# Identity products on the tensor engine around the transposes of two norms

## The chip, the cores and the metric

The kernel runs on one core of a Trainium2 chip. The metric is the device time of one execution in microseconds (us). TensorE (PE in the profile, with PEld for its weight loads) multiplies, VectorE (DVE) and ScalarE (ACT) work on what it leaves in PSUM, GpSimd (POOL) adds and moves rows, SyncE (SP) issues the loads of the weights.

## The reference, cut to what matters

A decoder trunk of two layers over 256 tokens of 1024 features, in float32. Layer 0 mixes tokens by a gated linear recurrence and then runs a dense feed-forward; layer 1 mixes them by dilated attention over shared keys and values and then runs two of eight experts for each token. Each part starts with an RMS norm of the residual stream.

```
def rms_norm(x, g):
    xf = x.astype(jnp.float32)
    y = xf * lax.rsqrt(jnp.mean(xf * xf, axis=-1, keepdims=True) + EPS)
    return (y * g.astype(jnp.float32)).astype(x.dtype)
...
hn = rms_norm(h, ffn_norm[layer])
h = h + swiglu(hn, ffn_w_gate[i], ffn_w_up[i], ffn_w_down[i])
...
keys, values = shared_kv(h, kv_norm, w_kv, pos)
hn = rms_norm(h, attn_norm[layer])
h = h + dilated_mixer(hn, dil_w_q[j], dil_w_out[j], keys, values, pos)
```

Nothing of this is changed. The two norms that matter here are the one in front of the feed-forward (norm 1) and the pair in front of attention (norm 2, two gains over the same stream).

## The kernel before, in words

Each engine runs a program of its own, written out by hand in the order in which it is to run, and the engines meet at semaphores. All weights are streamed: SP loads 1 MB tiles, ACT rounds a tile to a high part (L933), DVE subtracts to get the low part (L1216), and PE makes each product from three passes (L551, L552, L553). Such a pass reads fp32r operands. A plain float32 product, such as L610, stands in the trace as two matmuls.

The stages follow each other: recurrence, its output rows, norm 1, feed-forward, norm 2, attention, its output rows, norm 3, router, experts, final norm. At the end of a stage the output rows lie in four banks of PSUM (banks 0 to 3, two for each half of the tokens). A norm then runs in this way:

- `residual` (L1238): DVE adds the banks to the stream h, two pieces for each half of the tokens (L1247). The first half of the tokens is done early, since PE finishes its rows first.
- `inverse_norm` (L918 to L920): ACT squares, sums, and takes the reciprocal root.
- `scale_norm` (L1219): DVE multiplies the stream by that root and the gain, in pieces of 512 columns (L1227).
- `transposed_norm` (L538): PE waits for each piece and transposes it in four blocks against the identity (L543), into one bank for each piece. Norm 1 has four pieces, in banks 4 to 7; norm 2 has eight, in banks 4 to 7 and 0 to 3.
- `hi_norm` (L935): ACT copies each transposed piece as the high part (L939).
- `lo_norm` (L1230): DVE subtracts to get the low part (L1235). Its pieces are queued on DVE behind all pieces of `scale_norm`.
- PE waits for all low parts at once and starts the first product of the next stage.

The transposes of norm 1 are called at L679, those of norm 2 at L707. What stands before each call is the last of the output rows (L676 and L704).

Of the kernel before, what the change touches and what calls it, by code (L numbers as in the profile page):

```python
# [35 lines left out]
P = 128  # L36
# [148 lines left out]
def trunk_kernel(nc, t, out):  # L185
    with ExitStack() as ctx:
# [40 lines left out]
        def bank(b, n=512):  # L227
            return ps[:, 512 * b:512 * b + n]
# [6 lines left out]
        def cc(name):  # L235
            a, b = CONSTS[name]
            return cst[:, a:b]
# [5 lines left out]
        ident, eps, one = cc("ident"), cc("eps"), cc("one")  # L243
# [291 lines left out]
        def _(pe):  # L535
            mm = nc.tensor.matmul

            def transposed_norm(n):  # L538

                for x, (dst, src, tt, q, b) in enumerate(NORM_PARTS[n]):  # L540
                    pe.wait_ge(hn_ready[n], x + 1)
                    for k in range(4):
                        last = nc.tensor.transpose(bank(b)[:, k * P:(k + 1) * P], src[:, tt, (4 * q + k) * P:(4 * q + k + 1) * P], ident)  # L543
                        if k == 3:
                            last.then_inc(hn_transposed[n], 1)
                        elif n == 0 and k < 2 and tt == 0:
                            last.then_inc(weights_used, 1)
# [46 lines left out]

            pe.wait_ge(consts_in, 16)
            transposed_norm(0)
            pe.wait_ge(hT_ready[0], 2 * TT)
            def head_states(p):
# [77 lines left out]
            output_rows([rows2, hg_rows(3)], first_done=proj_out[0])  # L676


            transposed_norm(1)  # L679

            def ff_down(i, n, t=0, per=0, buf=0):

                take_load(n, t, per)
                pe.wait_ge(ff_act, i + 1)
                return n, lambda w, k, tt: act_ff_hl[:, buf, w, k, tt * P:(tt + 1) * P]
# [18 lines left out]
            output_rows([ff_down(FF_PAIRS - 1, AT - 1, buf=1)], first_done=ff_sum)  # L704


            transposed_norm(2)  # L707
            pe.wait_ge(hT_ready[2], 4 * TT)
            def head_group(g, more):
# [92 lines left out]
            for tt in range(TT):  # L802
                for k in range(KT):
                    last = mm(bank(0)[:, tt * NEXP:(tt + 1) * NEXP], hT_router[:, k, tt * P:(tt + 1) * P], router[:, k, :],  # L804
                              start=(k == 0), stop=(k == KT - 1))
# [974 lines left out]
```

## Time and profile before

| | us |
|---|---|
| median of 3 runs | 1645.53 |
| lowest and highest run | 1645.16, 1649.49 |
| the profiled execution, own time | 1645.22 |
| its span, first to last instruction | 1643.4 |
| PE busy | 1585.3 (96%) |
| DVE busy | 1323.1 (81%) |
| ACT busy | 1009.5 (61%) |
| mean granted clock of TensorE | 0.988 |

The span is what the trace covers; the own time holds 1.8 us more around it. A granted clock of 1.00 is the full 2.4 GHz, 0.50 is 1.2 GHz. The busy time of PE counts modelled ends of pipelined matmuls, so the distance from one start to the next is the better measure of its pace.

### The profile page before, as it was taken

To read this page: it belongs to the slowest core of one execution; us is meant where nothing else is said; L and a number is where in the kernel's file an instruction comes from. 1 tells how busy PE (TensorE), PEld (TensorE's weight loads), DVE (VectorE), ACT (ScalarE), POOL (GpSimd) and SP (SyncE) were. 2 spreads that over 40 slices of the span, in tenths; PEclk is the share of its full clock that TensorE was granted. 3 is DMA by queue.
4 is the path that set the end of the run, shared out by engine and by line. 5 is a ranking of instruction groups with operands and counts; after the bars stand their busy time and mean duration, and the time that the engine had idled before them with its cause. 6 is when DMAs were issued, how large, how long until landed. Compare 5 with 4: busy or idle time off the path is not lost.

```text
span 1643.4 us, 24745 instructions
## 1 busy us (share of the span) xinstructions
PE 1585.3 (96%) x9332; PEld 1377.9 (84%) x9332; DVE 1323.1 (81%) x1211; ACT 1009.5 (61%) x844; POOL 88.6 (5%) x43
## 2 busy tenths in 40 slices
PE   6998999989999998899999999999999999999997
PEld 6996999979999896788888888888888888888886
DVE  5786555579889885688898988888988888988887
ACT  5565443443443444477777777777777777777775
POOL 0000000003214130000000000000000000000000
PEclk9999999999999998799999999999999999999999
DMA  7353555536234236589999999999999999999992
GB/s 284 115 196 122 205 195 188 211 135 231 97 134 162 93 129 257 217 340 377 386 383 377 381 363 370 391 375 375 390 361 376 389 369 374 384 362 373 411 372 101
DMA packets 66236, 466.33 MB, mean 284 GB/s; under 512 B 7409, under 2 KB 7665, under 8 KB 11153
## 3 DMA queue, kind: packets, MB, share of 16 engines
q1 hardware_dynamic: 64224, 458.80, 71.8%
q0 software_dynamic: 1968, 6.95, 1.6%
q8 instruction: 28, 0.46, 0.1%
q14 instruction: 16, 0.12, 0.0%
HBM read 459.43 MB, written 6.29 MB: 283 GB/s over the span
## 4 chain that ended last, share of the span: by engine, by line
PE 60%; issue 33%; POOL 4%; DVE 1%; DMA 1%; ACT 0%; SPq 0%; POOLq 0%; DVEq 0%
PE ps L551 19%; PE ps L552 19%; PE ps L553 19%; POOL arena L1699 4%; PE ps L852 1%; DMA gain<-in_gains 1%; PE ps L804 0%; PE ps L840 0%; PE ps L742 0%; PE ps L897 0%; DVE split L1216 0%; PE ps L543 0%; SPq L433 0%; DVE arena L1422 0%; PE ps L820 0%
## 5 line engine op out<-in xcount | busy, mean ns | idle before, releaser
L1216 DVE TENSOR_TENSOR split<-raw,split 128x2048 fp32r<-128x2048 f32 x373 | 860.9, 2313 | 171.7 <-ACT split L933 168.3
L933 ACT CAST split<-raw 128x2048 fp32r<-128x2048 f32 x373 | 712.5, 1911 | 286.2 <-PE ps L553 285.1
L551 PE MATMUL ps<-split,frarena 128*128 128x512 f32 (+1 forms) x1656 | 633.6, 383 | 3.3 <-DVE frarena L1352 2.0
L553 PE MATMUL ps<-split,frarena 128*128 128x512 f32 (+1 forms) x1656 | 626.8, 379 | 0.0
L552 PE MATMUL ps<-split,frarena 128*128 128x512 f32 (+1 forms) x1656 | 626.7, 378 | 0.0
L551 PEld LDWEIGHTS ps<-split,frarena 128*128 128x128 f32 x1656 | 311.1, 188 | 61.4 <-DVE split L1216 2.2
L553 PEld LDWEIGHTS ps<-split,frarena 128*128 128x128 f32 x1656 | 311.0, 188 | 60.4
L552 PEld LDWEIGHTS ps<-split,frarena 128*128 128x128 f32 x1656 | 311.3, 188 | 56.9
L551 PE MATMUL ps<-hT,split 128*128 128x256 f32 x672 | 189.1, 281 | 7.9 <-DVE hT L1235 6.5
L552 PE MATMUL ps<-hT,split 128*128 128x256 f32 x672 | 187.7, 279 | 0.0
L553 PE MATMUL ps<-hT,split 128*128 128x256 f32 x672 | 187.7, 279 | 0.0
L551 PEld LDWEIGHTS ps<-hT,split 128*128 128x128 f32 x672 | 128.1, 191 | 10.5 <-DVE hT L1235 7.1
L552 PEld LDWEIGHTS ps<-hT,split 128*128 128x128 f32 x672 | 127.6, 190 | 0.4
L553 PEld LDWEIGHTS ps<-hT,split 128*128 128x128 f32 x672 | 127.5, 190 | 0.0
L1216 DVE TENSOR_TENSOR split<-cst,split 128x2048 fp32r<-128x2048 f32 x40 | 91.6, 2290 | 14.6 <-ACT split L933 14.2
L1699 POOL TENSOR_TENSOR arena<-arena 128x512 f32<-128x512 f32 x20 | 67.9, 3397 | 529.9 <-DVE arena L1422 529.9
L933 ACT CAST split<-cst 128x2048 fp32r<-128x2048 f32 x40 | 76.3, 1909 | 10.7 <-PE ps L553 10.7
L1422 DVE TENSOR_TENSOR arena<-ps,cst 32x512 f32<-32x512 f32 x96 | 66.0, 687 | 6.8 <-POOL arena L1699 5.6
L1156 ACT CAST frarena<-ps 128x384 fp32r<-128x384 f32 x56 | 26.9, 480 | 63.5 <-PE ps L852 63.5
L551 PE MATMUL ps<-frarena,split 128*128 128x256 f32 x192 | 54.9, 286 | 4.4 <-DVE frarena L1235 4.1
L552 PE MATMUL ps<-frarena,split 128*128 128x256 f32 x192 | 54.4, 283 | 0.0
L553 PE MATMUL ps<-frarena,split 128*128 128x256 f32 x192 | 54.3, 283 | 0.0
(212 smaller groups left out, 1208.4 us busy)
## 6 DMA issues: line engine op xcount, KB each, us to landing
raw<-in_moe_w_gate SPq DMA_DIRECT2D x96, 1024.0 KB, 6.8
raw<-in_moe_w_up SPq DMA_DIRECT2D x96, 1024.0 KB, 6.9
raw<-in_moe_w_down SPq DMA_DIRECT2D x88, 1024.0 KB, 7.1
raw<-in_w_kv SPq DMA_DIRECT2D x24, 1024.0 KB, 6.0
raw<-in_hgrn_w_in SPq DMA_DIRECT2D x16, 1024.0 KB, 6.1
cst<-in_moe_w_up SPq DMA_DIRECT2D x16, 1024.0 KB, 6.9
cst<-in_moe_w_down SPq DMA_DIRECT2D x16, 1024.0 KB, 5.9
raw<-in_dil_w_q SPq DMA_DIRECT2D x12, 1024.0 KB, 8.5
```

Source lines behind the costliest of these rows:

```text
L551: mm(out, stationary(0), moving(0), start=start, stop=False, **more)
L552: mm(out, stationary(0), moving(1), start=False, stop=False, **more)
L553: return mm(out, stationary(1), moving(0), start=False, stop=stop, **more)
L852: last = nc.tensor.transpose(bank(4)[:, f * CAP:(f + 1) * CAP], act_e[0:CAP, f * P:(f + 1) * P], ident[0:CAP, 0:CAP])
L933: nc.scalar.copy(split[:, SPLIT_OF[n], 0, :], raw_of(n)).then_inc(hi_ready, 1)
L1156: nc.scalar.copy(actT[:, c % 2, 0, :, 0:CAP], bank(4)[:, 0:4 * CAP].rearrange("p (a b) -> p a b", a=4)).then_inc(actT_hi, 1)
L1216: v.tensor_tensor(split[:, s, 1, :], raw_of(n), split[:, s, 0, :].bitcast(F32), ALU.subtract).then_inc(split_ready, 1)
L1422: last = v.tensor_tensor(rot[b:b + 32], src[a:a + 32], two(sin[a:a + 32, :]), ALU.mult)
L1699: nc.gpsimd.tensor_tensor(buf, buf, rot, ALU.add).then_inc(rope_done, 1)
```

## The change

A helper issues plain float32 products of the identity with itself into the first 128 columns of a bank. Eight go into bank 7 ahead of the transposes of norm 1, five into bank 0 behind them, and eight into bank 7 ahead of the transposes of norm 2. They wait for nothing and signal nothing, and nothing reads what they write before it is written anew. Nothing is put behind the transposes of norm 2.

```diff
+            def keep_busy(b, times):
+
+                for _ in range(times):
+                    mm(bank(b)[:, 0:P], ident, ident, start=True, stop=True)
+
...
             output_rows([rows2, hg_rows(3)], first_done=proj_out[0])
 
 
+            keep_busy(7, 8)
             transposed_norm(1)
+            keep_busy(0, 5)
 
...
             output_rows([ff_down(FF_PAIRS - 1, AT - 1, buf=1)], first_done=ff_sum)
 
 
+            keep_busy(7, 8)
             transposed_norm(2)
```

## Rows read from the trace of the kernel before

**Rows 1.** The page: busy time, share of the span, instructions of each engine.
```profile
PE 1585.3 (96%) x9332; PEld 1377.9 (84%) x9332; DVE 1323.1 (81%) x1211; ACT 1009.5 (61%) x844; POOL 88.6 (5%) x43
```
**Rows 2.** The timeline of PE around norm 1: start, length, engine, line, count, idle before.
```profile
154.53 0.39 PE L552 MATMUL ps<-split,frarena 128*128 128x512 f32 x1
154.76 0.40 PE L553 MATMUL ps<-split,frarena 128*128 128x512 f32 x1
157.20 1.32 PE L543 MATMUL ps<-cst,hn 128*128 128x128 f32 x8 [2.04 <-DVE hn L1227]
159.07 1.32 PE L543 MATMUL ps<-cst,hn 128*128 128x128 f32 x8 [0.55 <-DVE hn L1227]
162.12 0.38 PE L551 MATMUL ps<-hT,split 128*128 128x256 f32 x1 [1.73 <-DVE hT L1235]
162.34 0.28 PE L552 MATMUL ps<-hT,split 128*128 128x256 f32 x1
162.46 0.29 PE L553 MATMUL ps<-hT,split 128*128 128x256 f32 x1
```
**Rows 3.** The timeline of PE around norm 2.
```profile
342.36 0.40 PE L553 MATMUL ps<-split,frarena 128*128 128x512 f32 x1
...
344.80 1.32 PE L543 MATMUL ps<-cst,hn 128*128 128x128 f32 x8 [2.04 <-DVE hn L1227]
...
348.78 1.32 PE L543 MATMUL ps<-cst,arena 128*128 128x128 f32 x8
354.22 0.38 PE L551 MATMUL ps<-frarena,split 128*128 128x256 f32 x1 [4.12 <-DVE frarena L1235]
```
**Rows 4.** Stretches of norm 1: PE, PEld, DVE, ACT, POOL busy, granted clock, DMA.
```profile
154.00:156.00 2.00, 1.16 (x6) 0.60 (x4) 0.80 (x2) 0.00 (x0) 0.00 (x0) 1.00 0.00 0
156.00:158.00 2.00, 0.79 (x5) 0.56 (x6) 1.81 (x3) 1.44 (x3) 0.00 (x0) 1.00 0.00 0
158.00:160.00 2.00, 1.45 (x10) 0.97 (x10) 1.74 (x3) 1.40 (x4) 0.00 (x0) 1.00 0.00 0
160.00:162.00 2.00, 0.39 (x4) 0.15 (x2) 2.00 (x4) 1.92 (x3) 0.00 (x0) 1.00 0.00 0
162.00:164.00 2.00, 1.88 (x16) 1.88 (x17) 1.23 (x2) 1.98 (x2) 0.00 (x0) 1.00 0.00 0
```
**Rows 5.** The same view of the stretches behind the transposes of norm 2.
```profile
352.00:354.00 2.00, 0.00 (x0) 0.00 (x0) 2.00 (x4) 2.00 (x2) 0.00 (x0) 1.00 0.00 0
354.00:356.00 2.00, 1.78 (x10) 1.78 (x11) 2.00 (x2) 0.31 (x1) 0.00 (x0) 0.70 0.00 0
356.00:358.00 2.00, 2.00 (x12) 2.00 (x11) 0.36 (x1) 0.00 (x0) 0.00 (x0) 0.50 0.00 0
358.00:360.00 2.00, 2.00 (x18) 2.00 (x18) 0.00 (x0) 0.00 (x0) 0.00 (x0) 0.95 0.00 0
```
**Rows 6.** The timeline of PE: first and last product at the low clock, first behind.
```profile
354.80 0.40 PE L552 MATMUL ps<-frarena,split 128*128 128x256 f32 x1
...
357.98 0.39 PE L552 MATMUL ps<-frarena,split 128*128 128x256 f32 x1
358.20 0.29 PE L553 MATMUL ps<-frarena,split 128*128 128x256 f32 x1
```
**Rows 7.** The timeline of PE: a plain float32 128x128 product, four of them.
```profile
44.22 1.06 PE L610 MATMUL ps<-arena 128*128 128x128 f32 x8
```
**Rows 8.** The timeline of PE at norm 3: transposes behind a wait, at the low clock.
```profile
653.34 3.68 PE L543 MATMUL ps<-cst,hn 128*128 128x128 f32 x16 [3.69 <-DVE hn L1227]
```
**Rows 9.** The timeline of PE in the last group of attention, behind a wait.
```profile
620.42 2.28 PE L742 MATMUL ps<-cst,gain 128*128 128x128 f32 x12 [2.74 <-DVE gain L1455]
```
**Rows 10.** The stretches around it, as in rows 4.
```profile
620.00:621.00 1.00, 0.58 (x5) 0.58 (x6) 0.96 (x3) 1.00 (x5) 0.00 (x0) 1.00 0.02 8
621.00:622.00 1.00, 1.00 (x7) 0.91 (x6) 0.93 (x5) 0.55 (x2) 0.00 (x0) 0.52 0.00 0
```
**Rows 11.** The timelines of ACT and DVE in norm 1: last pieces of each step.
```profile
158.26 1.41 DVE L1227 SCALAR_TENSOR_TENSOR hn<-h,rstd,gain 128x512 f32<-128x512 f32 x2 [0.45 <-ACT rstd L920]
159.59 2.48 DVE L1235 TENSOR_TENSOR hT<-ps,hT 128x512 fp32r<-128x512 f32 x4
...
159.76 1.25 ACT L939 CAST hT<-ps 128x512 fp32r<-128x512 f32 x2 [0.57 <-PE ps L543]
```
**Rows 12.** The timelines of ACT and DVE in norm 2: last pieces of each step.
```profile
349.47 1.25 ACT L939 CAST frarena<-ps 128x512 fp32r<-128x512 f32 x2
...
352.89 1.27 DVE L1235 TENSOR_TENSOR frarena<-ps,frarena 128x512 fp32r<-128x512 f32 x2
```

## The prediction, on record before the changed kernel was run

> **What bounds the kernel now.** I read the page first: PE is busy for 96% of the span and no other engine for more than 81% [rows 1]. So the time is the time of PE's products, plus the few places where PE stands still, plus the places where its clock is low. The change speaks to the last two at norm 1 and norm 2. The timeline of PE therefore came next, to see how long PE waits there and for whom, then the stretches with the granted clock, to see what such a wait does to the products behind it, and last the timelines of ACT and DVE, to see how much slack the transposes have.
>
> At norm 1, PE waits 2.04 us for the first normalised piece, 0.55 us for the third, and 1.73 us for the low parts, each time for DVE [rows 2]. At norm 2 it waits 2.04 us ahead of the transposes and 4.12 us behind them, again for DVE [rows 3]. These waits are set by DVE's chain of residual, scaling and low parts, and no identity product makes DVE faster. All that filler on PE can do is keep the clock up. So the question is where the clock falls in this trace, and whether the filler stands in front of such a fall.
>
> It does not fall at norm 1. All stretches from 154 to 164 us have a granted clock of 1.00 [rows 4], and the second and third product behind the norm start 0.12 us apart [rows 2]. It falls once at norm 2, but behind the transposes: 1.00 until 354, then 0.70, 0.50, and 0.95 [rows 5]. That fall comes at the end of the 4.12 us wait. The other two falls also stand right behind a wait: the one in attention behind 2.74 us [rows 9, 10], and at norm 3 the transposes behind 3.69 us run 3.68 us for sixteen [rows 8], where four batches of eight at full clock took 1.32 us each [rows 2, 3].
>
> **The change part by part.** The price of one identity product comes from the nearest row, a plain float32 128x128 product. Four of them are eight matmuls in 1.06 us [rows 7]; with 0.28 us for the length of the last (that of a short product [rows 2]), (1.06 - 0.28) / 7 = 0.11 us from start to start. I take that, since it is the same type and shape in the same two matmuls. The other end is the pace of transposes at the low clock, 3.68 / 16 = 0.23 us [rows 8], for the case that the loading of the identity is not hidden beside the product. Transposes at full clock lie between, at 1.32 / 8 = 0.165 us [rows 2]. Below 0.11 us there is nothing to win, as these products stand in waits.
>
> *Eight ahead of the transposes of norm 1.* They are 16 matmuls. The last product of the output rows starts at 154.76 and its like are 0.23 us apart [rows 2], so the first identity product starts at 154.99. The last starts 15 x 0.11 = 1.7 us later, at 156.7, and ends at 157.0. The transposes are not released before 157.20 [rows 2]. Cost: nothing, hidden by DVE's residual and scaling, with 0.2 us left. If that cover is too short, the transposes start late; of that the second batch takes back the 0.55 us for which PE waited before it [rows 2], and ACT's last copy of norm 1 ends at 159.76 + 1.25 = 161.01 while DVE comes to the last low part at about 159.59 + 3 x 0.6 = 161.4 [rows 11], another 0.4 us. So 0.95 us of lateness is free.
>
> *Five behind the transposes of norm 1.* Ten matmuls from 160.39 (159.07 + 1.32) take 9 x 0.11 + 0.28 = 1.3 us, so they end at 161.7, with 0.4 us left before DVE's last low part lets the first product of the feed-forward go at 162.12 [rows 2]. Cost: nothing. Here there is no further slack: each 0.1 us of overrun is 0.1 us of the end.
>
> *Eight ahead of the transposes of norm 2.* From 342.36 + 0.23 = 342.6 to 344.3 and 344.6 with the last one's length, against 344.80 [rows 3]. Cost: nothing. The slack behind is larger: ACT's last copy ends at 350.72 and DVE only comes to the last low part at about 352.89 + 0.6 = 353.5 [rows 12], since its low parts are queued behind all eight scalings. So 2.8 us of lateness is free.
>
> *What they give.* The clock at norm 1 is 1.00 already [rows 4], so the thirteen products there have nothing to win in this execution. The eight at norm 2 stand ahead of transposes that also run at full clock (1.32 us a batch [rows 3]). The one fall that a filler could win back is at 354.8, and the change puts nothing into the 4.12 us ahead of it. What that fall costs: the products from 354.80 to 357.98 are 15 distances of 0.212 us [rows 6] instead of 0.12 [rows 2], so 15 x 0.09 = 1.4 us, and it stays.
>
> The first products behind both norms start 0.22 us apart instead of 0.12 [rows 2]; the wait for the low parts stays in front of them, so I count no gain there.
>
> The Trainium skill has a rule on these transposes. On the page "TensorE: Matmul & The Clock Gate", in "Part 4: PE-mode transpose", it says that transposes do not count as work that raises or holds the engine's clock in the way in which products do. By that rule PE would be at rest for all of the 7 us from 155.16 to 162.12 at norm 1, the clock would be low there, and the filler would lift it. The trace of this execution disagrees: 1.00 throughout [rows 4].
>
> **Sum.** 0 + 0 + 0 - 0 against the profiled execution's own 1645.22 us gives 1645.2 us. The median of the runs shown is 0.3 us above that, so the profiled execution stands for them.
>
> **The rivals.** *The clock holds at the start of attention (1643.8 us).* If what decides the fall at 354.8 reaches back past the transposes, the eight products ahead of them could hold the clock, and the 1.4 us comes back: 1645.2 - 1.4. For it speaks that the clock did not fall at once in the wait but near its end [rows 3, 5]. Against it: 5.3 us of transposes lie between the filler and the wait, and elsewhere a wait of 2.74 us was enough [rows 9, 10].
>
> *The clock does fall at norm 1, in other executions (1643.8 us).* One profiled execution shows one course. If the clock is near its fall there and most executions of before have lost about the same 1.4 us at norm 1, the filler takes it back. For it: the waits of 2.04 and 1.73 us are not far below 2.74 us. Against it: 1.00 in all rows of norm 1 [rows 4], and the profiled execution is no faster than the lowest run (1645.16), as it would be if the others paid a fall that it was spared. This is also how the skill's rule above would show itself.
>
> *The filler is longer than the waits (slower, 1646.5 us).* If each matmul takes p us from start to start, the second group overruns from 10 p = 1.7, that is p = 0.17, and the first costs from 16 p = 2.05 + 0.95, p = 0.19. At p = 0.23 the first costs 3.7 - 3.0 = 0.7, the second 2.3 - 1.7 = 0.6, the third nothing (1.6 us late against 2.8 free): +1.3 us. For it: transposes against the same identity run at 0.165, near the point from which it decides, and small matmuls behind a wait start slowly. Against it: the row of the same shape shows 0.11 [rows 7], and p would have to be twice that.
>
> **How the numbers follow.** No change: 0.60, with 1644.7 to 1646.0 as its own range. Clock held in front of attention: 0.12. Clock won at norm 1: 0.13. Filler too long: 0.12. Something not seen here, such as one more fall of the clock in attention (+1.4 us): 0.03. The predicted time is that of the likeliest, 1645.2. The range goes from 1643.5, below both gains of 1.4 us, to 1648.0, above the filler's bound with another 1.4 us for a fall. What this kernel's timing can tell from no change is 0.3%, or 4.9 us. All cases lie inside that: both gains together give 2.8 us, and the filler would need 26 p - 4.7 + 16 p - 4.9 = 4.9, p = 0.35 us, above all that the rows show. So within 0.3%: 0.96, faster 0.02, slower 0.02.
>
> **What would show it.** In the profile after, PE's timeline should show 16, 10 and 16 matmuls of the new line at 0.11 us each, the transposes released again by DVE and about 2.4 us behind the last product of the rows, and the first product of the feed-forward 7.4 us behind that last start, as before. Behind norm 2 the stretches should again show the clock at 0.50 for some 3 us, behind the same wait of about 4.1 us. The forecast is wrong if that fall is gone, if the rows of norm 1 hold a wait of the transposes for PE itself, or if the time leaves the range.

## The result, and the profile after

The kernel after takes 1641.11 us as the median of 14 runs (1638.07 to 1645.28). The kernel before, run beside it on the same chip, takes 1645.23 (14 runs, 1641.66 to 1649.81). The ratio is 0.9973, with a 95% interval of 0.9961 to 0.9984. That is 4.1 us by the medians and 4.4 by the ratio: just inside the 0.3% that the prediction took as its bound for no change, but with an interval that lies clear of 1. The forecast was 1645.2, and the measured median lies 2.4 us below the range. The profiled execution of after took 1639.06 us, with a span of 1637.2, 6.2 us shorter than that of before.

The page of after gives the busy times (share of the span, instructions):

```profile
PE 1584.1 (97%) x9374; PEld 1376.5 (84%) x9374; DVE 1323.4 (81%) x1211; ACT 1009.8 (62%) x844; POOL 88.6 (5%) x43
```

Against [rows 1], PE has 42 more matmuls and as many more weight loads: the 21 products, two of each for one product. Its busy time is 1.2 us lower all the same; less of its work ran at the low clock, as the stretches further down show.

I went to the places of the change first. PE's timeline of after at norm 1, then at norm 2 (start, length, line, operation, count, and in brackets the idle time before it with what ended it; L541 are the products, L548 the transposes, L556 the first pass of a product):

```profile
154.32 1.95 PE L541 MATMUL ps<-cst 128*128 128x128 f32 x16
156.52 1.32 PE L548 MATMUL ps<-cst,hn 128*128 128x128 f32 x8 [0.26 <-DVE hn L1235]
158.40 1.32 PE L548 MATMUL ps<-cst,hn 128*128 128x128 f32 x8 [0.55 <-DVE hn L1235]
159.55 1.28 PE L541 MATMUL ps<-cst 128*128 128x128 f32 x10
161.45 0.38 PE L556 MATMUL ps<-hT,split 128*128 128x256 f32 x1 [0.62 <-DVE hT L1243]
...
342.65 1.95 PE L541 MATMUL ps<-cst 128*128 128x128 f32 x16
344.85 1.32 PE L548 MATMUL ps<-cst,hn 128*128 128x128 f32 x8 [0.26 <-DVE hn L1235]
348.83 1.32 PE L548 MATMUL ps<-cst,arena 128*128 128x128 f32 x8
354.28 0.58 PE L556 MATMUL ps<-frarena,split 128*128 128x256 f32 x1 [4.13 <-DVE frarena L1243]
```

The products lie inside the waits of [rows 2, 3]. The waits are still ended by DVE, and they have only become shorter on PE's side. The first product of the feed-forward starts 7.4 us behind the last product of the rows, as before. Behind norm 2 the wait of 4.1 us and the fall of the clock stand as in [rows 5]. The stretches of after there (PE, PEld, DVE, ACT, POOL busy with counts, granted clock, DMA share, GB/s):

```profile
352.00:354.00 2.00, 0.00 (x0) 0.00 (x0) 2.00 (x4) 2.00 (x2) 0.00 (x0) 0.99 0.00 0
354.00:356.00 2.00, 1.72 (x8) 1.73 (x9) 2.00 (x2) 0.36 (x1) 0.00 (x0) 0.50 0.00 0
356.00:358.00 2.00, 2.00 (x13) 2.00 (x13) 0.42 (x1) 0.00 (x0) 0.00 (x0) 0.65 0.00 0
```

So at both places the profile is as forecast, and nothing is won there. (In what follows a gain is always a norm's weight vector, a load of 0.5 MB from in_gains; what is won in time is called a saving.) From the first product of the experts on (680.61 us in before, 674.42 in after) both executions take 962.8 us. The 6.2 us lie in front of that, and 5.8 of them behind 627 us, at norm 3 and the router, where no line was changed. The scalings of norm 3 on DVE and the transposes behind them on PE, in after:

```profile
650.91 2.87 DVE L1235 SCALAR_TENSOR_TENSOR hn<-h,rstd,gain 128x512 f32<-128x512 f32 x4 [0.32 <-DMA gain<-in_gains]
651.72 2.77 PE L548 MATMUL ps<-cst,hn 128*128 128x128 f32 x16 [2.45 <-DVE hn L1235]
```

And DVE's scalings in before:

```profile
652.53 2.74 DVE L1227 SCALAR_TENSOR_TENSOR hn<-h,rstd,gain 128x512 f32<-128x512 f32 x4 [1.56 <-DMA gain<-in_gains]
```

DVE waits for a gain that SP loads: 1.56 us in before, 0.32 in after. PE's wait ahead of the transposes is 3.69 [rows 8] against 2.45. The clock follows. The stretches of before over router and gather:

```profile
655.00:659.00 4.00, 3.33 (x17) 2.92 (x15) 0.27 (x1) 3.19 (x5) 0.00 (x0) 0.50 1.02 418
...
671.00:675.00 4.00, 3.24 (x16) 3.24 (x17) 3.79 (x14) 0.00 (x0) 1.11 (x1) 0.50 0.99 399
675.00:679.00 4.00, 4.00 (x21) 4.00 (x21) 1.81 (x8) 0.48 (x1) 0.00 (x0) 0.50 0.72 258
```

The same of after:

```profile
655.00:659.00 4.00, 3.83 (x29) 3.84 (x30) 2.06 (x1) 1.91 (x2) 0.00 (x0) 0.85 1.03 423
...
671.00:675.00 4.00, 2.76 (x21) 2.51 (x21) 2.23 (x10) 0.96 (x2) 0.00 (x0) 0.95 0.59 231
```

In before the clock is low from 651.8 to 679.1 without a break, in after from 657.8 to 671.4. From the first transpose of norm 3 to the first product of the experts it is 680.61 - 653.34 = 27.27 us in before and 674.42 - 651.72 = 22.70 in after. That is 4.57 us of the 6.19. Another 1.24 is the shorter wait for the gain. The rest, 0.38, stood already ahead of norm 3.

Why did the gain come earlier? SP's own timeline (DMA issues, with the time that SP spent on them), before:

```profile
638.31 0.43 SPq L433 DMA_DIRECT2D raw<-in_moe_w_gate  x1
638.79 1.88 SPq L433 DMA_DIRECT2D raw<-in_moe_w_up  x1
640.72 0.93 SPq L466 DMA_DIRECT2D gain<-in_gains  x2
```

and after:

```profile
637.93 0.43 SPq L433 DMA_DIRECT2D raw<-in_moe_w_gate  x1
638.41 0.79 SPq L433 DMA_DIRECT2D raw<-in_moe_w_up  x1
639.25 1.00 SPq L466 DMA_DIRECT2D gain<-in_gains  x2
```

One issue of a weight tile takes 1.88 us instead of 0.79, and the first of the two gains, that of norm 3, is issued 1.5 us later. It would be easy to stop there, but the queue in front of the gain was late already. SP issues four tiles of 1 MB one behind the other, the first at 637.47 us in before and at 637.09 in after, and the gains behind them. The DMA view of that first tile (KB, and us from issue to landing), before and then after:

```profile
raw<-in_moe_w_up SPq DMA_DIRECT2D x1, 1024.0 KB, 6.2
raw<-in_moe_w_up SPq DMA_DIRECT2D x1, 1024.0 KB, 4.9
```

In both executions the other three tiles land some 2.5 us apart behind it, and the gain 1.3 us behind the last of them. So the gain is late by as much as the first tile is; the long issue adds nothing to that.

The DMA view of before has one more thing in this moment, the stretch 638 to 640, while that tile was on its way: a packet on queue 8, which fetches instructions (packets, MB, share of 16 engines):

```profile
q8 instruction: 1, 0.02, 5.4%
```

In after this packet lies between 630 and 632, well ahead of these loads. In the whole execution there are 28 such packets before and 29 after. The 42 matmuls and 42 weight loads have made PE's program longer, and it would follow that the place has moved at which its next block of instructions is fetched. The experiments put that to the test.

### The profile page after: what moved, and what is told of

Same layout as the page of the kernel before. It is cut to its first block, busy times and chain, and to the rows that moved or that the text cites. A ratio compares the mean times of both kernels' runs of the same rounds, so it can differ in the third digit from the quotient of the medians.

```text
span 1637.2 us, 24829 instructions
## 1 busy us (share of the span) xinstructions
PE 1584.1 (97%) x9374; PEld 1376.5 (84%) x9374; DVE 1323.4 (81%) x1211; ACT 1009.8 (62%) x844; POOL 88.6 (5%) x43
## 4 chain that ended last, share of the span: by engine, by line
PE 61%; issue 33%; POOL 4%; DVE 1%; ACT 0%; POOLq 0%; DVEq 0%
PE ps L556 20%; PE ps L558 19%; PE ps L557 19%; POOL arena L1707 4%; PE ps L860 1%; PE ps L848 0%; PE ps L750 0%; PE ps L812 0%; PE ps L905 0%; ACT hn L926 0%; DVE arena L1430 0%; PE ps L828 0%; PE ps L765 0%; PE ps L740 0%; DVE split L1224 0%
## 5 line engine op out<-in xcount | busy, mean ns | idle before, releaser
L556 PE MATMUL ps<-split,frarena 128*128 128x512 f32 (+1 forms) x1656 | 633.6, 383 | 3.3 <-DVE frarena L1360 2.0
L556 PEld LDWEIGHTS ps<-split,frarena 128*128 128x128 f32 x1656 | 311.1, 188 | 61.3 <-DVE split L1224 2.3
L556 PE MATMUL ps<-hT,split 128*128 128x256 f32 x672 | 189.1, 281 | 6.8 <-DVE hT L1243 5.3
L556 PEld LDWEIGHTS ps<-hT,split 128*128 128x128 f32 x672 | 128.0, 191 | 9.4 <-DVE hT L1243 5.9
L1164 ACT CAST frarena<-ps 128x384 fp32r<-128x384 f32 x56 | 26.9, 481 | 63.5 <-PE ps L860 63.5
L556 PE MATMUL ps<-frarena,split 128*128 128x256 f32 x192 | 54.7, 285 | 4.6 <-DVE frarena L1243 4.1
```

The source lines that it names most:

```text
L556: mm(out, stationary(0), moving(0), start=start, stop=False, **more)
L1164: nc.scalar.copy(actT[:, c % 2, 0, :, 0:CAP], bank(4)[:, 0:4 * CAP].rearrange("p (a b) -> p a b", a=4)).then_inc(actT_hi, 1)
```

## The experiments

Theory A is that the products act where they stand, through the clock at norm 1 and norm 2. Its rival is called E in the expectations below: the products act by being there at all, since a longer PE program moves the fetch away from SP's loads. (Some expectations say that the fetch falls on SP's issue of the gain; as shown above, what it delays is the tile ahead.) B, C, D and F stand for scatter between runs, for any work in the waits, for a favoured place in the comparison, and for a chance row in the first profile. Ratios are against before on the same chip, with the 95% interval.

**After again, and its parts.** `e1_after` is the kernel after. The others, run beside it:

```diff
--- after
+++ e2_norm1
-            keep_busy(7, 8)
             transposed_norm(2)
--- after
+++ e3_norm2
-            keep_busy(7, 8)
             transposed_norm(1)
-            keep_busy(0, 5)
--- after
+++ e4_few (products of 8 columns; 7, 4 and 7 of them)
-                    mm(bank(b)[:, 0:P], ident, ident, start=True, stop=True)
+                    mm(bank(b)[:, 0:NEXP], ident, ident[:, 0:NEXP], start=True, stop=True)
```

> The changed kernel again, unchanged. Theory A (the clock of TensorE falls at norm 1 or norm 2 in many executions of the kernel before, though not at norm 1 in the one that was profiled, and the identity products prevent it): 2.5 to 5 us faster than before, as in the first comparison. Theory B (scatter: the two profiles differ by 5.8 us behind 627 us, where nothing was changed, by the moment at which the clock falls at norm 3 and by when a gain lands; the change itself is worth 0 to 1 us): between 1.5 us faster and 1.5 us slower. Theory C (what counts is that PE has any work in these waits, not how much it does to the clock): as A.

> Only the products around the transposes of norm 1 (eight ahead, five behind), none at norm 2. Theory A: most of the gain, 2 to 4 us faster than before, since 16 transposes at norm 1 stand between two waits and the stage behind is bound by PE from 163 to 342 us. Theory B: no difference beyond 1.5 us.

> Only the eight products ahead of the transposes of norm 2. Theory A: 0 to 1 us faster, since the 4.1 us wait behind the transposes stays and the clock falls there in any case; its profile, with nothing added at norm 1, should show in one more execution whether the clock falls between 154 and 166 us. Theory B: no difference beyond 1.5 us.

> The three groups stand where they stand in the changed kernel and take about as long, but each product has 8 columns instead of 128 (seven, four and seven products, 0.15 us for each of their matmuls by the row of the router's products). In the trace of before the clock stayed at 0.50 through 7 us of such products of 8 columns at the router. Theory A: no gain, within 1 us of before, and in some profile the clock falls at norm 1. Theory C: the whole gain, as the changed kernel. Theory B: no difference beyond 1.5 us.

| | median | ratio | interval |
|---|---|---|---|
| e1_after | 1640.68 | 0.9978 | 0.9966 to 0.9991 |
| e2_norm1 | 1642.09 | 0.9980 | 0.9967 to 0.9993 |
| e3_norm2 | 1642.61 | 0.9981 | 0.9971 to 0.9991 |
| e4_few | 1641.56 | 0.9981 | 0.9971 to 0.9991 |

Each part alone gives what the whole gives, even where the products are small. That is not a sum of parts. In e4_few the small products don't even hold the clock at norm 1, as its stretches show:

```profile
159.00:162.00 3.00, 3.00 (x15) 2.87 (x14) 2.57 (x5) 2.30 (x3) 0.00 (x0) 0.50 0.00 0
162.00:165.00 3.00, 3.00 (x15) 3.00 (x15) 2.29 (x1) 2.97 (x3) 0.00 (x0) 0.50 0.00 0
```

and yet it is 0.9981. Theory A cannot carry the saving, and no interval reaches 1, which speaks against the scatter of B.

**Products somewhere else, and the gain earlier.** `p1_before` and `p2_before_look` are the kernel before. `p3_pad` and `p5_pad1` put products behind the transposes of norm 0 (at 12.6 us in p3's trace, some 630 us ahead of the gain), and none at norms 1 and 2. `g1_gain` adds no product; SP issues the gains for norm 3 and the final norm after three of the seven expert tiles. `g1b_gain` and `s0_gain` are the same kernel on further chips, `g2_gain_after` is after with this edit.

```diff
--- before
+++ p3_pad (p5_pad1: one instead of ten)
             transposed_norm(0)
+            for _ in range(10):
+                mm(bank(0)[:, 0:NEXP], ident, ident[:, 0:NEXP], start=True, stop=True)
--- before
+++ g1_gain
-            load_moe(0, range(RAWS), MOE)
+            load_moe(0, range(3), MOE)
             sp.wait_ge(o_evac, GROUPS * UNITS + 1)
             load_gain(4, 0)
             load_gain(5, 1)
+            load_moe(0, range(3, RAWS), MOE)
```

> The kernel before, unchanged, in the place of a changed one, since all four edits so far came out about 3 us faster, the one with few columns too. Theory D (the comparison favours whatever stands in that place): 2 to 4 us faster than before. Theory E (the kernel before has a cost of its own that each edit of PE's program removes): within 1 us of before, and its profile shows again what the first profile of before had and the five others did not: DVE waits some 1.5 us for a gain at norm 3, PE waits 3.7 us ahead of those transposes, and the stage from there to the experts takes 27 us instead of 23 to 25. Theory F (that row was chance): within 1 us, and the wait for the gain is 0.3 us as in the others.

> One more look at the kernel before, for its profile: theory E has the wait of 1.5 us for the gain at norm 3 again, theory F has 0.3 us. Whether the clock falls between 154 and 168 us is read from it too (theory A: in some executions).

> The kernel before with ten products of 8 columns behind the transposes of norm 0, where PE waits 4.7 us at the low clock in any case, and nothing at norm 1 and norm 2. It adds about as many instructions to PE's program, ahead of all that the change touches. Theory E in the form that more instructions shift PE's program: 2 to 4 us faster. Theory A and a cost that sits at norm 1 and norm 2: no difference beyond 1 us.

> The kernel before with one product of 8 columns behind the transposes of norm 0 instead of ten: two matmuls and their weight loads. If it counts that PE's program has been lengthened at all: 3 us faster. If it counts when the fetch of instructions between 636 and 644 us falls, as theory E has it, so short an insertion leaves it on SP's issue: within 1 us of before, with the wait of 1.5 us for the gain and PE's 3.7 us ahead of the transposes of norm 3 in its profile.

> The kernel before with the two gains for norm 3 and the final norm issued by SP ahead of the last four of seven expert tiles instead of behind them, so that the gain lands some 5 us earlier. If the wait for the gain (1.5 us in the profile of before) and the fall of the clock that follows it make the difference, as theory E has it: 2 to 4.5 us faster, with no products added, and PE waits 2.1 us ahead of the transposes of norm 3. If the gain is not what counts: within 1 us.

> The kernel before with the gains for norm 3 issued early, again, as the partner of the next one. Theory E (the gain lands late in the kernel before because a fetch of 16 KB of instructions falls on SP's issue of it): 3 to 4.5 us faster than before, as the first time.

> The changed kernel with the gains issued early in the same way. What this one is faster than the one above is what the identity products do for the clock at norm 1 and norm 2. Theory A in its small form (the clock falls at norm 1 in most executions, but mostly while PE waits anyhow, and at norm 2 it costs nothing): 0.5 to 1.5 us. If the products were the source of the whole gain: 3 us or more. If they do nothing: 0.

> The kernel before with the gains for norm 3 issued early, as partner of the next three on the same chip: 4 to 6 us faster than before.

| | median | ratio | interval |
|---|---|---|---|
| p1_before | 1645.56 | 0.9998 | 0.9989 to 1.0007 |
| p2_before_look | 1647.23 (one run) | | |
| p3_pad | 1641.51 | 0.9975 | 0.9963 to 0.9987 |
| p5_pad1 | 1645.37 | 1.0006 | 0.9997 to 1.0015 |
| g1_gain | 1641.35 | 0.9979 | 0.9966 to 0.9991 |
| g1b_gain (5 runs) | 1638.86 | 0.9964 | 0.9951 to 0.9976 |
| s0_gain | 1642.72 | 0.9982 | 0.9970 to 0.9993 |
| g2_gain_after | 1640.66 | 0.9986 | 0.9971 to 1.0001 |

Ten products of 8 columns far from any norm in question give the whole saving, with nothing added to the waits of norms 1 and 2, so C falls. One gives nothing. Moving the gain's issue and adding no product gives it too (s0 3.4 us by the medians, where 4 to 6 were expected). The kernel before in the place of a changed one gives nothing (p1), and its long wait for the gain came again in p1 and p2, so D and F fall. The two together don't give more: g2 was expected 0.5 to 1.5 us below g1b, beside it on the same chip, and its median lies 1.8 above. Its interval just takes in 1; four of its twelve runs took 1647 to 1649 us, and none of g1b's five did. So the saving is a matter of when the gain for norm 3 lands and not of the clock at norms 1 and 2.

The fetch moves with the length of PE's program, as E needs it. With so many matmuls put in ahead of it (the kernels of the last group among them), it starts within these stretches, of which single executions take one part or another:

| matmuls added | kernels | fetch, us |
|---|---|---|
| 0 | before, p1, p2, g1, g1b, s0 | 638 to 642 |
| 2, 10 | p5, s2 | 636 to 638, 640 to 642 |
| 16 | e3 | 636 to 638 |
| 20, 26, 32 | p3, e2, s1 | 632 to 636 |
| 36, 42 | e4, after, e1, g2 | 630 to 632 |
| 52, 94 | s3, x1 | 628 to 630 |

In all eight profiles of the first two lines of this table the fetch starts 1.1 to 3.6 us behind the issue of the first of the four tiles. There that tile lands 6.1 to 7.6 us after its issue; in the other ten profiles, with no fetch on it, it is 4.7 to 4.9. The first tile of p1 and g1, with the fetch, and of p3, without:

```profile
raw<-in_moe_w_up SPq DMA_DIRECT2D x1, 1024.0 KB, 6.2
raw<-in_moe_w_up SPq DMA_DIRECT2D x1, 1024.0 KB, 6.2
raw<-in_moe_w_up SPq DMA_DIRECT2D x1, 1024.0 KB, 4.9
```

Where the gain for norm 3 stands behind the four tiles, it lands 14.8 to 15.9 us after the first one's issue with the fetch (before, p1, p2, p5) and 13.6 to 13.7 without (after, e1, e2, e3, e4, p3).

The long issue of SP comes and goes beside this. In p1 it is the second of the two gains, that of the final norm, when the first had been issued in good time, and norm 3's gain is late all the same:

```profile
639.44 0.79 SPq L433 DMA_DIRECT2D raw<-in_moe_w_up  x1
640.27 1.97 SPq L466 DMA_DIRECT2D gain<-in_gains  x2
640.77 1.47 SPq L466 DMA_DIRECT2D gain<-in_gains  x1
...
653.20 2.74 DVE L1227 SCALAR_TENSOR_TENSOR hn<-h,rstd,gain 128x512 f32<-128x512 f32 x4 [1.58 <-DMA gain<-in_gains]
```

(The third line shows the second gain of the line above it by itself.) In p2 it is the second gain too (1.36 us). In p5 it is the tile ahead of the gains, as in before:

```profile
638.10 1.73 SPq L433 DMA_DIRECT2D raw<-in_moe_w_up  x1
639.87 0.92 SPq L466 DMA_DIRECT2D gain<-in_gains  x2
```

In s0 it is the tile behind the four, with 2.31 us. In g1 the fetch is still at 640 to 642 and the first tile late, but no issue is stretched (nor in g1b and s2), and the gains were issued 7 us earlier:

```profile
633.02 0.91 SPq L466 DMA_DIRECT2D gain<-in_gains  x2
...
639.51 0.76 SPq L433 DMA_DIRECT2D raw<-in_moe_w_up  x1
640.32 0.44 SPq L433 DMA_DIRECT2D cst<-in_moe_w_up  x1
...
652.41 1.65 PE L544 MATMUL ps<-cst,hn 128*128 128x128 f32 x8 [2.04 <-DVE hn L1228]
```

In the four profiles with the fetch on the first tile and the gains behind it, DVE waits 1.40 to 2.53 us for the gain, and PE 3.5 to 4.7 us ahead of the transposes. In the others with SP's old order the waits are 0.17 to 0.32 and 2.29 to 2.45 us; with the gains early DVE waits for no gain at all, and PE 2.04 us where no products stand in that wait. That much is shown. How a fetch holds up a tile's transfer, and at times an issue of SP, is not.

The clock's part is less firm. From the first transpose of norm 3 to the first expert product it is 27.0 to 27.4 us in before, p1 and p2. It is 22.7 to 25.5 in eleven of the twelve profiles with a short wait or none and no products at norm 3. Two profiles go against the rest: p5, with the long wait, has 23.4 in a run 5 us below its own median, and g1, with none, has 26.9 in a run 2.7 us above its own. In both the time goes with the spell of low clock more than with the wait. So the long wait makes the long spell likely, and something else has a part in it.

**What the products at norm 1 and norm 2 are worth by themselves.** Once the gain is early, the fetch plays no part, and the products can be weighed alone. `s1_no_five` has the gains early and the two groups of eight, `s2_five` the gains early and the five. `s3_best` has the gains early, nothing at norm 1 or ahead of norm 2, and products in waits with a fall of the clock behind them; `x1_more` has after's products besides, without the last ten:

```diff
             transposed_norm(2)
+            pe.wait_ge(hT_ready[2], 1)
+            keep_busy(4, 16)
             pe.wait_ge(hT_ready[2], 4 * TT)
...
                     feature_major(0, AT + 9, hTkv, g, 9)
+                else:
+                    keep_busy(0, 10)
...
+            keep_busy(7, 8)
             transposed_norm(3)
...
+            keep_busy(2, 12)
             pe.wait_ge(chosen_ready, 1)
...
+            keep_busy(2, 6)
             pe.wait_ge(built, 1)
...
+            keep_busy(2, 10)
             pe.wait_ge(table_ready, 1)
```

> Gains early, eight products ahead of the transposes of norm 1 and eight ahead of norm 2, none behind the transposes of norm 1. If the five behind the transposes cause the slower pace of the feed-forward: no runs some 5 us above the rest, feed-forward 182.7 us long, and a median 0 to 1 us below the kernel with the gains early alone. If the eight cause it: some runs 5 us above the rest here too.

> Gains early and only the five products behind the transposes of norm 1. If these cause the slower pace: a quarter to a half of the runs 4 to 6 us above the rest. If not: no such runs, and within 1 us of the kernel with the gains early alone.

> An attempt at a better kernel: the changed kernel with the gains early, and identity products in the other waits ahead of a fall of the clock: sixteen behind the transposes of norm 2 (4.1 us), ten in the last group of attention (2.7 us), eight ahead of the transposes of norm 3 (2.0 us), twelve and six in the router's waits (3.1 and 1.7 us). If the clock then holds at the start of attention and in the last group and is low for less than half as long at the router: 1.4 + 1.4 + 3 to 5 us less than the changed kernel with the gains early, some 1634 to 1637 us. If the products of 8 columns at the router bring the clock down all the same: 1.4 + 1.4 us less.

> Gains early, no products at norm 1 and none ahead of norm 2, but sixteen behind the transposes of norm 2, ten in the last group of attention, eight ahead of norm 3, and twelve, six and ten in the waits of the router and ahead of the experts. In the profile of the kernel that had these and the products at norm 1 too, the clock did not fall at the start of attention and in the last group (1.4 us each), and the stretch from the transposes of norm 3 to the experts took 21.9 us instead of 24.8. Without the slower pace of the feed-forward: 3 to 6 us less than the kernel with the gains early alone, some 1634 to 1637 us. If the products behind norm 2 bring the slower pace into attention: no better.

| | median | ratio | interval |
|---|---|---|---|
| s1_no_five | 1642.26 | 0.9981 | 0.9968 to 0.9994 |
| s2_five | 1641.66 | 0.9974 | 0.9962 to 0.9986 |
| x1_more | 1639.75 | 0.9967 | 0.9955 to 0.9980 |
| s3_best | 1639.39 | 0.9959 | 0.9947 to 0.9971 |

s0_gain, on the same chip as s1, s2 and s3, is 0.9982. The products at the norms add nothing that these runs can tell. The expectation that the five cause a few runs some 5 us above the rest missed: s0 and s1, without them, have such runs too (and the feed-forward of s1's profile took 184.9 us, not the expected 182.7). So did that of 1634 to 1637 us for x1 and s3; they took 1639.75 and 1639.39.

s3_best has the lowest ratio, though the intervals of g1b and x1 overlap with its own. Beside it on the same chip s0 is 1642.72 - 1639.39 = 3.3 us slower by the medians, and the two intervals only just meet. It fills what the change left open, the wait behind norm 2 and those around norm 3. Its timeline of PE, at the first product of attention and at the first transposes of norm 3:

```profile
354.44 0.38 PE L557 MATMUL ps<-frarena,split 128*128 128x256 f32 x1 [0.34 <-DVE frarena L1249]
...
648.50 1.32 PE L549 MATMUL ps<-cst,hn 128*128 128x128 f32 x8 [0.26 <-DVE hn L1241]
```

and its stretches:

```profile
353.00:356.00 3.00, 2.65 (x23) 2.46 (x23) 3.00 (x4) 1.54 (x1) 0.00 (x0) 1.00 0.00 0
657.00:660.00 3.00, 3.00 (x16) 3.00 (x16) 2.44 (x18) 2.77 (x3) 0.00 (x0) 0.50 0.77 224
663.00:666.00 3.00, 2.77 (x25) 2.58 (x25) 2.58 (x10) 0.00 (x0) 1.12 (x1) 1.00 0.94 396
```

In this profile, of a run 2.8 us below its own median, the fall of [rows 5] is gone, and that behind norm 3 is down to 655.2 to 662.1 us. Which of its groups of products gives how much was not tried.

## Why the prediction was wrong

**The price of a product held.** Sixteen matmuls take 1.95 us, so they are (1.95 - 0.28) / 15 = 0.11 us from start to start, as worked out from [rows 7].

**The waits as cover held.** Forecast were 0.2 us left ahead of norm 1's transposes and 0.4 behind them. Measured are 0.26 and 0.62, and 0.26 at norm 2. The slack counted behind norm 2 held as well: from the first transpose to the first product of attention it is 9.4 us in every profile, also where the clock was low during the transposes.

**The fall behind norm 2 stayed**, with its wait, in every profile that has no products behind these transposes. The rival in which the eight ahead of them hold it fell. So did the rival of a filler that is too long.

**The rival of a fall at norm 1 in other executions was true as a fact and small in price.** The prediction argued from 1.00 in one profile [rows 4]. Among the eleven profiles without products of 128 columns at norm 1 the clock fell there in eight, and in none of the five with both groups of them. With the eight alone it fell (s1), with the five alone it did not (s2), one profile each. p1_before is the kernel before, and its stretches read otherwise than [rows 4]:

```profile
158.00:160.00 2.00, 2.00 (x9) 1.70 (x10) 1.55 (x3) 1.55 (x6) 0.00 (x0) 0.50 0.00 0
160.00:162.00 2.00, 1.56 (x8) 1.32 (x7) 2.00 (x4) 1.50 (x3) 0.00 (x0) 0.69 0.00 0
162.00:164.00 2.00, 1.04 (x9) 1.04 (x10) 0.91 (x2) 1.98 (x2) 0.00 (x0) 1.00 0.00 0
```

Where it fell like this, during the transposes (p1, p2, g1), the way from the first transpose to the first product grew from 4.92 to at most 5.2 us, and the feed-forward kept its 182.7 us. Only where the fall reached into the feed-forward did it cost more: 184.3 to 184.6 us in e3, e4, p3, p5 and s0, so 1.6 to 1.9 us, and 184.9 in s1. But e4 and p3, with such a fall, are as fast as after, so this is not where the saving comes from. The rule weighed in the prediction, from the Trainium skill's "TensorE: Matmul & The Clock Gate", "Part 4: PE-mode transpose", was set aside on the 1.00 of one execution. The 0.50 during the transposes of p1 agrees with it, the 1.00 of before, g1b and s3 does not. Nor does the rise in p1: the clock is back at 1.00 from 161.2 us, 1.7 us ahead of the first product (162.96), with nothing but transposes on PE since the last product of the rows (155.5).

**The step that failed is the Sum.** It counted what the inserted instructions execute and where, 0 + 0 + 0 - 0, and took the rest of the kernel as standing still. One term was missing from it: the instructions must also be fetched. A PE program longer by 84 instructions moves its fetches, and in before one of them fell on the weight tiles that SP had queued ahead of the gain for norm 3, some 480 us behind the first of these products. The first tile landed 6.2 us after its issue instead of 4.9, and the gain behind it late by as much. What that cost, by the profiles: the wait for the gain, 1.56 against 0.32 us, so 1.24 us in PE's wait as well (3.69 against 2.45); and the longer low clock behind it, where the way from the first transpose of norm 3 to the first expert product is 27.2 us on the mean of before, p1 and p2 against 24.0 of after, e1, e2, e3, e4 and p3, so about 3.2 (p5, with 23.4, is left out). Together that is 4.4 us, where the medians of after and p3 lie 4.1 and 4.3 below those of before beside them. The split between the two terms is an estimate from a few profiles, each of one run, and the second term is the less certain.

The row that could have raised the question stood in the trace of before: DVE's wait for a gain at norm 3, 1.56 us, and PE's 3.69 us ahead of it [rows 8]. The prediction used that row for the clock and did not ask what ended DVE's wait.

The Trainium skill's "Runtime: NRT & Kernel Launch", section "Instruction fetch mechanics", has each engine's instructions come in blocks of 16 KiB, over a DMA queue that its sequencer drives by itself, and says: "The cost of crossing a 16 KiB boundary is one DMA tail-bump, mostly hidden." Queue 8 agrees with the block's size: 29 packets with 0.48 MB in after. The cost does not agree in this one place: with the fetch at 638 us a load of SP landed 1.4 us later, and the kernel lost some 4. The other 27 were not followed one by one.

## What to carry to other kernels

Where a small edit gives more than its own place in the trace can, compare the stages first: a stage that nobody touched and that changed is the lead. Add a control that changes only the length of the program, such as ten tiny products in a harmless place, before a saving is put down to what the inserted work does. Where something lands late, follow its queue back to the first load that was late, and not only to the instruction that took long. And a small load that a norm will wait for should not be last on its queue behind megabytes of prefetch: moving the two gains ahead of four weight tiles gave, without any product, what this change gave by chance.

## What was not expected of the hardware

A fetch of 16 KB of instructions went with a late 1 MB load: 6.1 to 7.6 us instead of 4.7 to 4.9, in eight of eight profiles where it fell on the first of the four tiles, and the loads queued behind it were late by as much. In five of the eight an issue of SP was stretched too, to 1.4 to 2.3 us; no other issue of SP in any of the 18 profiles took more than 1.2.

The products of the feed-forward have two paces at a granted clock of 1.00. In the profile of e2_norm1 one pass takes 281 ns on the mean:

```profile
L558 PE MATMUL ps<-hT,split 128*128 128x256 f32 x333 | 93.7, 281 | 0.0
```

and in that of e1_after 276:

```profile
L558 PE MATMUL ps<-hT,split 128*128 128x256 f32 x339 | 93.7, 276 | 0.0
```

From start to start it is 118 ns against 113, and the feed-forward takes 187.3 us instead of 182.7. Only e2 and x1 kept the slow pace to the end. But after and s1 have it in the first 15 to 20 us of the feed-forward; this is after from 163 to 176 us:

```profile
L558 PE MATMUL ps<-hT,split 128*128 128x256 f32 x38 | 10.7, 281 | 0.0
```

There it costs after 0.7 us (183.4 instead of 182.7). So four of the six profiles with eight products of 128 columns ahead of the transposes of norm 1 have the slow pace, and none of the twelve without them. That makes the filler itself a suspect for a cost of up to 4.6 us in an execution; no run tested it, and the cause stays open.
